# RWKV stage: a tile's turns, the background's sums of squares and the spreads of scales as 64x64 products over both shared PSUM banks

### What does this kernel compute?

```python
def _rwkv_prepare(...):
    kk = heads(k * k_k)
    kk = kk * lax.rsqrt(jnp.sum(kk * kk, axis=-1, keepdims=True) + EPS)
    ...
def step(S, xs):                      # _rwkv_scan
    w_t, kk_t, a_t, k_t, v_t, r_t = xs
    sa = jnp.einsum('bhvk,bhk->bhv', S, kk_t)
    S = S * w_t[:, :, None, :] - sa[..., None] * (kk_t * a_t)[:, :, None, :] + v_t[..., None] * k_t[:, :, None, :]
    y = jnp.einsum('bhvk,bhk->bhv', S, r_t)
...
def _rwkv_out(...):
    mu = jnp.mean(y, axis=-1, keepdims=True)
    var = jnp.mean(jnp.square(y - mu), axis=-1, keepdims=True)
    yn = ((y - mu) * lax.rsqrt(var + GN_EPS)) * lnx_w + lnx_b
    ...
```

### What does the change do?

The seven transposes of a tile's step 0 (128x128) become 28 products of 64x64 with the identity, laid out by head and by bank. The turn of X0 (two 128x128 transposes into B2 behind step 3's products, copied by ScalarE, ACT, at step 3) becomes eight 64x64 products at the end of step 2 in the tile's own banks; ACT copies them at step 2, after DVE's masking of that step (it waits for m_out), and step 3 on PE waits for this copy. The sums of squares and the spreads become eight 64x64 products each over B1 and B2; the sums move one slot later, into the slot of the second LoRA product, and one reading of both banks on ACT serves them all. The letter s goes from ACT_ORDER; the other letters stay in order. Long parts are cut.

```diff
-    LORA, SUMS, SPREAD, GATE, BONUS = (0, 2), 1, 4, 6, 8
+    LORA, SUMS, SPREAD, GATE, BONUS = (0, 2), 2, 4, 6, 8
...
-    ACT_ORDER = ["qcglkOMNsd", "OkNqcsgldM", "sqNOdMlcgk", "qsgOkdMNlc", "qdlgsckOMN",
-                "cMNlgOkqds", "kscldMNOqg", "dsNlkqgOMc", "gksOcNMlqd", "cgkdsNMqOl"]
+    ACT_ORDER = ["qcglkOMNd", "OkNqcgldM", "qNOdMlcgk", "qgOkdMNlc", "qdlgckOMN",
+                "cMNlgOkqd", "kcldMNOqg", "dNlkqgOMc", "gkOcNMlqd", "cgkdNMqOl"]
...
-            def spread(inv):
-                for tl in range(2):
-                    for h in range(2):
-                        mm = pe.matmul(B1[HALF[h], 256 + tl * P:256 + (tl + 1) * P],
-                                       inv[:, 2 * tl + h:2 * tl + h + 1].to_broadcast([P, 64]), K.eye[:, :],
+            def spread(k, inv):
+                pe.wait_ge(b2_read, B2_USED[k])
+                for c in range(2):
+                    for tl, h in both:
+                        mm = pe.matmul(B12[HALF[h], tl, 256 + c * CL:256 + (c + 1) * CL],
+                                       inv[HALF[tl], 2 * c + h:2 * c + h + 1].to_broadcast([CL, CL]), K.eye2[HALF[tl], :],
+                                       start=True, stop=True)
+                return mm
...
+            def token_sums(x, col):
+                for c in range(2):
+                    for tl, h in both:
+                        mm = pe.matmul(B12[HALF[tl], 1 - h, col + c:col + c + 1],
+                                       x[HALF[h], tl * P + c * CL:tl * P + (c + 1) * CL], K.ones[HALF[h], 0:1],
                                        start=True, stop=True)
...
-                    flat = banks(s).rearrange("p b c -> p (b c)")
+                    def turn(x, src):
+                        for c, hp in both:
+                            mm = pe.matmul(bank(s, hp)[HALF[c], x * CL:(x + 1) * CL], src(hp, c), K.eye2[HALF[hp], :],
+                                           start=True, stop=True)
+                        return mm
                     for d in range(2):
-                        pe.transpose(flat[:, d * P:(d + 1) * P], ar[:, d, 0, :], K.eye[:, :])
-                        for kind, src in enumerate((R.beta, R.kappa)):
-                            pe.transpose(flat[:, 256 * (1 + kind) + d * P:256 * (1 + kind) + (d + 1) * P],
-                                         src[:, g % 3, d, tl * P:(tl + 1) * P], K.eye[:, :])
-                    mm = pe.transpose(flat[:, 768:896], R.v[:, g % 3, tl * P:(tl + 1) * P], K.eye[:, :])
-                    mm.then_inc(turned[s], 1)
+                        turn(d, lambda hp, c: ar[HALF[hp], d, 0, HALF[c]])
+                        turn(2 + d, lambda hp, c: R.beta[HALF[hp], g % 3, d, toks(c)])
+                        turn(4 + d, lambda hp, c: R.kappa[HALF[hp], g % 3, d, toks(c)])
+                    turn(6, lambda hp, c: R.v[HALF[hp], g % 3, toks(c)]).then_inc(turned[s], 1)
...
+                    for h in range(2):
+                        for c, d in both:
+                            mm = pe.matmul(bank(s, c)[HALF[d], 256 + h * CL:256 + (h + 1) * CL],
+                                           XT0[HALF[c], s, 2 * h + d, :], K.eye2[HALF[c], :], start=True, stop=True)
                     mm.then_inc(crossed[s], 1)
...
                     if j == 0:
                         pe.wait_ge(m_out[s], turn + 1)
+                        pe.wait_ge(x0_out[s], turn + 1)
...
-                    if j == 0:
-                        pe.wait_ge(b2_read, B2_USED[k])
-                        for h in range(2):
-                            mm = pe.transpose(B2[:, 256 + h * P:256 + (h + 1) * P],
-                                              XT0[:, s, 2 * h:2 * h + 2, :].rearrange("p d c -> p (d c)"), K.eye[:, :])
-                        mm.then_inc(b2_ready, 1)
...
-                    if j == 0:
-                        pe.wait_ge(b2_read, x_read(i))
...
             def lora(k):
                 g, r = prep(k)
+                if uses_both(k):
+                    act.wait_ge(b2_ready, b2_after(k))
...
+                t = tail_at(k, 1)
+                if t is not None:
+                    n = tails_before(*t)
+                    act.wait_ge(one_set, 5)
+                    if n:
+                        act.wait_ge(inv_v_done, n)
+                    ins = act.activation(R.sv[:, :].rearrange("p (c h) -> p h c", h=2), B12[:, ::-1, 260:262], ACT.Identity,
+                                         bias=R.geps[:, 0:1], scale=1.0 / 64)
+                if g is not None and r == SUMS:
+                    ins = act.activation(R.ss[:, :].rearrange("p (c h) -> p h c", h=2), B12[:, ::-1, 256:258], ACT.Identity,
...
+                                         bias=K.epsc[:, 0:1])
+                if uses_both(k):
+                    ins.then_inc(b2_read, 1)
...
-                    act.copy(AZ[:, s, :, 0:64].rearrange("p (h d) c -> p d h c", d=2),
-                             b0[:, 0:256].rearrange("p (d h c) -> p d h c", d=2, h=2))
-                    act.copy(TS[:, s, 0:10, :].rearrange("p k c -> p (k c)"),
-                             banks(s).rearrange("p b c -> p (b c)")[:, 256:896]).then_inc(tm_out[s], 1)
-                elif n == 3:
-                    act.wait_ge(b2_ready, B2_USED[k] + 1)
-                    act.copy(XX[:, s, :, 2:4, :].rearrange("p h c x -> p h (c x)"),
-                             B2[:, 256:512].rearrange("p (h c) -> p h c", h=2)).then_inc(b2_read, 1)
+                    act.copy(AZ[:, s, :, 0:64].rearrange("p (h d) c -> p h d c", d=2),
+                             banks(s)[:, :, 0:128].rearrange("p h (d c) -> p h d c", d=2))
+                    act.copy(TS[:, s, 0:10, :].rearrange("p (k h) c -> p h k c", h=2),
+                             banks(s)[:, :, 128:448].rearrange("p h (k c) -> p h k c", c=CL)).then_inc(tm_out[s], 1)
+                elif n == 2:
+                    act.wait_ge(m_out[s], turn + 1)
+                    act.copy(XX[:, s, :, 2:4, :].rearrange("p h c x -> p c h x"),
+                             banks(s)[:, :, 256:384].rearrange("p c (h x) -> p c h x", h=2)).then_inc(x0_out[s], 1)
...
+                by_tile = B12[:, :, 256:384]
+                tiles_of = lambda x: x.rearrange("p (t x) -> p t x", t=2)
                 if g is not None and r == SPREAD:
-                    ins = dve.scalar_tensor_tensor(R.kk[:, :], R.k_in[:, g % 2, :], R.vec[:, g // 5, 4:5], b, ALU.mult,
-                                                   ALU.mult)
+                    ins = dve.scalar_tensor_tensor(tiles_of(R.kk[:, :]), tiles_of(R.k_in[:, g % 2, :]),
+                                                   R.vec[:, g // 5, 4:5], by_tile, ALU.mult, ALU.mult)
```

More of the change, by code:

```diff
@@ L2235, in __init__ @@
         self.expo = keep("expo", [P, 4])
-        self.heads = keep("heads", [P, 2])
         self.geps = keep("geps", [P, 2])
@@ L2259, in sems @@
         return [K.sem(f"rw_{name}{s}") for s in range(n)]
-    turned, tm_out, pairs, masked, xt0_out, crossed, m_out = [sems(n) for n in (
-        "turned", "tm_out", "pairs", "masked", "xt0_out", "crossed", "m_out")]
+    turned, tm_out, pairs, masked, xt0_out, crossed, m_out, x0_out = [sems(n) for n in (
+        "turned", "tm_out", "pairs", "masked", "xt0_out", "crossed", "m_out", "x0_out")]
     p_done, p_out, sq_done, xt_out, z_done, z_out, w_done, w_out, o_done, o_out, y_out = [sems(n) for n in (
@@ L2330, in tail_at @@
             for j in range(1, 5):
-                if tail_slot(p, j) + [0, 2, (6, 5)[p == PAIRS - 1]][of] == k:
+                if tail_slot(p, j) + ([0, 2, 5] if p == PAIRS - 1 else [0, 3, 6])[of] == k:
                     return p, j
@@ L2373, in uses_b1 @@
         return bool(b1_job(k) or [x for x in scans(k) if x[2] < NC - 1 or latent(ORDER[direction(x[0], x[1])][x[2] // 2])])
[L2375 to L2381, removed]
     def side(j, h, d):
@@ L2391, in uses_b2, with uses_both, spreads @@
         g, r = prep(k)
-        return g is not None and (r in LORA or r == SUMS or r == GATE and latent_group(g)) or tail_at(k, 1) is not None
+        return g is not None and (r in LORA or r == GATE and latent_group(g)) or tail_at(k, 1) is not None
+    def uses_both(k):
+        g, r = prep(k)
+        return g is not None and r in LORA or tail_at(k, 1) is not None
+    def spreads(k):
+        g, r = prep(k)
+        return g is not None and r == SPREAD or tail_at(k, 2) is not None
     def direction(which, p):
@@ L2399, in rwkv_phase @@
         B1_USED[k] = sum(uses_b1(x) for x in range(FIRST, k))
-        B2_USED[k] = sum(uses_b2(x) + (turn_at(x) is not None) for x in range(FIRST, k))
+        B2_USED[k] = sum(uses_b2(x) for x in range(FIRST, k))
     def start_slot(which, p):
@@ L2408, in b1_after, with both_before, spread_before @@
         return B1_USED[k] + 1
-    def b2_rows(k):
-        return B2_USED[k] + (turn_at(k) is not None)
     def b2_after(k):
[L2416 to L2425, removed]
+        return B2_USED[k] + uses_b2(k)
+    def both_before(k):
```

(48 more changed lines are left out.)

### Where does the old version spend its time?

The page is one execution under the profiler, slowest core; times in us unless marked ns, Lnnn a source line. Parts: engine busy times, 40 slices in busy tenths (PEclk is TensorE's granted clock), DMA queues, the critical chain, the costliest instruction groups (busy, mean ns, idle before and its releaser), DMA issues. The chain is left out here.

```text
span 3285.5 us, 69300 instructions
## 1 busy us (share of the span) xinstructions
PE 3077.8 (94%) x30142; PEld 2526.8 (77%) x30142; DVE 1620.8 (49%) x2532; ACT 800.0 (24%) x1464; POOL 876.1 (27%) x493
## 2 busy tenths in 40 slices
PE   6998999999999999899979788988869999999999
PEld 4655888888888888788867577777758888888887
DVE  5613534545555454702256566777745534343434
ACT  4011221000000000410155566666522210011000
POOL 3212223323322333242211000000024433433342
PEclk9999999999999999999989899999969999999999
DMA  5431011222222221022120111111021111111111
GB/s 230 160 108 45 20 45 59 82 85 88 86 84 90 90 77 45 20 95 87 61 77 12 52 34 29 32 30 33 16 88 39 58 45 45 51 49 47 45 51 71
DMA packets 73333, 210.52 MB, mean 64 GB/s; under 512 B 8417, under 2 KB 26977, under 8 KB 72802
## 3 DMA queue, kind: packets, MB, share of 16 engines
q1 hardware_dynamic: 60242, 157.21, 15.0%
q10 hardware_dynamic: 12816, 49.16, 4.2%
HBM read 185.50 MB, written 20.84 MB: 63 GB/s over the span
## 5 line engine op out<-in xcount | busy, mean ns | idle before, releaser
L155 POOL TENSOR_TENSOR w_hi<-w_raw,zero 128x1024 fp32r<-128x1024 f32 x158 | 302.0, 1912 | 1240.9 <-PE ps L167 800.8
L167 PE MATMUL ps<-u_hi,w_hi 128*128 128x512 f32 (+1 forms) x2232 | 603.8, 370 | 4.6 <-DVE ffn_cv L861 2.2
L167 PE MATMUL ps<-u_lo,w_hi 128*128 128x512 f32 (+1 forms) x2232 | 600.4, 369 | 6.2 <-issue 6.2
L167 PE MATMUL ps<-u_hi,w_lo 128*128 128x512 f32 (+1 forms) x2232 | 599.8, 368 | 0.0
L167 PEld LDWEIGHTS ps<-u_hi,w_hi 128*128 128x128 f32 x2232 | 386.8, 188 | 102.7 <-issue 28.9
L859 DVE SCALAR_TENSOR_TENSOR ffn_cv<-ps,small,ffn_cv 128x1023 f32<-128x1023 f32 (+1 forms) x132 | 134.1, 1016 | 645.6 <-ACT ffn_cv L1278 644.0
L167 PEld LDWEIGHTS ps<-u_lo,w_hi 128*128 128x128 f32 x2232 | 387.1, 188 | 80.1 <-issue 7.2
L167 PEld LDWEIGHTS ps<-u_hi,w_lo 128*128 128x128 f32 x2232 | 387.1, 188 | 73.1
L1278 ACT ACTIVATE ffn_cv<-ps,small 128x1280 f32<-128x1280 f32 (+1 forms) x88 | 107.8, 1225 | 1233.9 <-PE ps L167 1222.4
L158 POOL TENSOR_TENSOR w_lo<-w_raw,w_hi 128x1024 fp32r<-128x1024 f32 x158 | 385.4, 2439 | 12.4
L702 DVE SCALAR_TENSOR_TENSOR h<-ps,mod,h 128x1024 f32<-128x1024 f32 x210 | 206.5, 1012 | 138.8 <-PE ps L1221 138.4
(11 more groups left out here) (366 smaller groups left out, 4928.4 us busy)
## 6 DMA issues: line engine op xcount, KB each, us to landing
w_raw<-in_ffn SPq DMA_DIRECT2D x132, 512.0 KB, 3.6
ada_tile<-in_ada_rows ACTq DMA_DIRECT2D x64, 512.0 KB, 4.1
ada_ring_s<-in_ada SPq DMA_DIRECT2D x22, 512.0 KB, 3.4
w_raw<-in_cd_in SPq DMA_DIRECT2D x20, 512.0 KB, 3.9
z_scratch<-cd_stage ACTq DMA_DIRECT2D x15, 640.0 KB, 5.4
ada_first<-in_ada SPq DMA_DIRECT2D x16, 512.0 KB, 15.5
h<-in_x SPq DMA_DIRECT2D x8, 640.0 KB, 8.2
ada_ring<-in_ada SPq DMA_DIRECT2D x10, 512.0 KB, 3.5
```

The costliest lines, as they stand in the source:

```text
L155: pool.tensor_tensor(hi, K.raw[:, raw, :], K.zero[:, 0:1].to_broadcast([P, KT * P]), ALU.add).then_inc(self.hi_done, 1)
L167: mm = pe.matmul(K.ps[:, slot, c, 0:width], wt[:, s, w], x[:, k, at:at + width], start=start and n == 0, stop=stop and n == 2)
```

### What were the times without the change?

| | us |
|---|---|
| median of three runs (lowest, highest) | 3284.4 (3283.55, 3288.5) |
| the profiled execution's own time | 3287.3 |
| its span | 3285.5 |

### What happened to the run time?

Run time went up by 3.0%.

The changed kernel takes 3383.2 us (median of four, 3376.7 to 3387.0) against 3284.0 us before on the same chip: a ratio of 1.0301, 95% interval 1.0276 to 1.0326, some 99 us. The direction was as forecast; the size lies beyond the range.

The account below looks back on a forecast made before the run. TensorE, busy about nine tenths of the RWKV stage in fixed order, was taken as the bound: 86 us of waits less 36 us of work gives 50 us slower, less a little absorbed by idle time: 3330 us, range 3290 to 3368.

Parts of the forecast that it names:

- 36 us off TensorE: RWKV stage: quarter-product turns save 0.41 us for each of 40 tiles, 16 us; X0, spreads and sums another estimated 20.
- The late copy: Slots 2 and 7: O's copy behind X0's, which waits for DVE's masking; TensorE stands 2.0 and 1.5 us, over 20 pairs.
- 86 us: All forecast waiting in the RWKV stage: 20 pairs of slots at 2.0 + 1.5 + 0.8 us.
- The 0.8 us for each slot 2: Slot 2: LoRA copies, now with the sums, come later and hold up the next slots by perhaps 0.8 us, 20 times.
- The way named as the strongest to the other side: Engines slip so TensorE rarely stands for O's copy; the 36 us are gained nearly whole, 3253 us; faster had chance 0.15.

### Why was the prediction right in direction and wrong in size?

**The main cause is the length of TensorE's instruction stream.** The forecast took 36 us off TensorE: 16 us because 28 quarter products load in 0.80 us where it read 1.21 us for a tile's seven transposes, and 20 us for X0, the spreads and the sums. The step that failed is that term: it priced TensorE's work by the time of its loads and put the number of its instructions at nothing. The turns do take 0.8 us as forecast, and TensorE's busy time from the first tile's turns to the last tile's is nearly the same before and after (450 and 454 us). But 28 float32 products are 112 instructions where seven transposes were 14, and in this stage TensorE's instructions came in packets of 256 that started never less than 3.2 us apart. Nearly all of TensorE's stops in the middle of a line (534 of 541 over 0.35 us, in eight kernels) come at the border of two such blocks of 256 and end some 1.2 to 1.6 us after a packet's end.

With the turns alone put into the kernel before, with no wait changed, the time rose by 1.56%, some 51 us, not fell by 16: from the last load ahead of a tile's turns to the first behind them the mean went from 1.18 to 1.60 us, and TensorE's idle time marked issue (no wait shown) from 37.8 to 73.2 us in the stage. With the same 28 products read as bfloat16, at half the instructions, it rose by 0.90%; their time in the array falls too, by some 23 us over the 40 tiles, so that this run supports the cause and doesn't prove it by itself. In five changed kernels the stage grew by 2.6 to 2.8 us for each packet more. Put over the whole change, 26 packets at that rate are 68 to 73 us: the greater part of the 99.

The Trainium skill, page "Runtime: NRT & Kernel Launch", section "Instruction fetch mechanics", says that an engine refills its instruction memory in blocks of 16 KiB, 256 instructions, fetching the next while it runs the current one, and that the cost is mostly hidden. The trace agrees on the blocks (16,384 bytes, some 252 loads and products each) and on the next one being fetched meanwhile (with the turns alone its packet starts a median 1.25 us into the block before). It doesn't agree on the hiding: TensorE's idle time marked issue is 37.8 us in this stage before the change and up to 118.7 us in the versions after.

**The late copy was real, and over-priced.** The forecast had ACT's copy of X0, which waits for DVE's masking, stand ahead of the copy with which TensorE begins its next slot, and put 70 of its 86 us on that wait. The wait is there, 39 times, 52.2 us in all against 0.5 before. But its price, as measured by taking it away, is less: with the turn of X0 alone put into the kernel before, moving O's copy and the LoRA reading ahead of X0's copy in ACT's order took the loss from 1.54% to 0.56%, some 32 us; the same move in the whole change took it from 3.01% to 2.25%, some 25 us. The rest of the wait was not lost time of its own: while TensorE stands for a semaphore, its next instructions arrive. With the late copy the turn of X0 alone shows 14.3 us of idle time under issue, with the order mended 56.0; and 49 of its 142 blocks of 256 begin within 1.65 us of their packet's end, with the order mended 109. Part of the 25 to 32 us may be TensorE's clock, which the forecast doesn't have: with the late copy the granted share of 2.4 GHz was 0.95 (whole change) and 0.96 (X0 alone), with the order mended 0.98 and 0.99. The runs don't separate the two.

**The 0.8 us for each slot 2, put on the LoRA copies,** are 16 us of the 86. In the whole change with O's copy moved ahead, moving the LoRA reading ahead too made 3352.7 us of 3360.9: some 8 us, all four executions of the one below all four of the other. Since the stage of the profiled executions is the same length (647.2 and 647.1 us), how it was gained isn't shown.

**The sum.** Forecast 86 - 36 = 50; measured 99: 25 to 32 us for the order and some 70 for the instructions. The two errors went against each other, or the miss would have been larger. The right direction is owed to this as well: 25 to 32 us for the order against a forecast gain of 36 would have come out slightly faster, so that it was luck that "slower" came true. The way named as the strongest to the other side, that the copy would rarely be what TensorE stands for, did not come: TensorE stood for it at 39 of 40 tiles.

**What was not run.** The spreads and the sums of squares were not run alone. The turns alone and the turn of X0 alone bring 16 and 5 of the 26 packets, so some 5 are left for them, about 14 us at the same rate; that is a subtraction. No run fixed the clock, and none changed how the packets are fetched; that the stops are the instruction stream's rests on where they fall, and on the loss going with the number of instructions in five kernels.

### What carries over to other kernels?

Where an engine runs short instructions in long runs, count its instructions as well as its busy time: here an added 256 cost 2.6 to 2.8 us of the stage, whatever they did, and one 128x128 float32 transpose (two instructions) was cheaper than the four 64x64 products (sixteen) that replace it, though the 28 products of a tile load in 0.81 us. Idle time marked issue in the middle of one line's run is the sign, and the instruction queue is the place to look: do the stops come every 256 instructions, right after a packet? And when a copy is moved to an earlier step, look at what stands behind it in its engine's fixed order; a wait found there should be priced with the other limits in view, since idle time of one kind can hide another.

### What did the runs show of the hardware?

TensorE stood in the middle of runs of quarter products for up to 2.3 us in rows marked issue, where the profile shows no wait. The packets of the instruction queue, 16,384 bytes each, took 1.0 to 1.1 us (the mean by kernel), and in none of the eight kernels did two start less than 3.23 us apart in the stage. With the turns alone as quarter products the next packet started a median 1.25 us after TensorE's first instruction of a block of 256, took 1.05 us, and TensorE went on a median 1.39 us after its end. A row of the stage's queue, after (packets, MB, share of 16 engines' span):

```profile
q8 instruction: 164, 2.69, 1.7%
```

This is 4 GB/s (2.69 MB in 671.6 us) on a queue that is idle most of the time: it was the order of request, landing and use that set the pace, not the rate of the transfer.
